# ScalarE's level exponentials ahead of the background row copies of the same level

### What does this kernel compute?

```python
def gla_chunked(q, k, v, glog, s0):
    ...
    def step(S, inp):
        qc, kc, vc, gc = inp
        bcum = jnp.cumsum(gc, axis=2)
        diff = jnp.where(causal, bcum[:, :, :, None, :] - bcum[:, :, None, :, :], -jnp.inf)
        att = jnp.einsum('bhid,bhjd,bhijd->bhij', qc, kc, jnp.exp(diff))
        o = (jnp.einsum('bhij,bhjv->bhiv', att, vc)
             + jnp.einsum('bhid,bhdv->bhiv', qc * jnp.exp(bcum), S))
        ...
```

### What does the change do?

In ScalarE's program the call of `rows` for level n moves behind the two exponentials of level n: at level n the rows of level n - 1 are done first, then the exponentials. The two value copies and the sample copy (`gtv0`, `gtv1`, `gts`) move behind the exponentials of level 0. The rows of the last level are done by the call inside `job(l, 'lv70')`, behind the key-decay exponential (L1445). TensorE's and VectorE's programs are the same.

```diff
                 A(GX[:, :, NP:T], GX[:, :, NP:T], ACT.Exp, scale=1.0 / 16.0).then_inc(ev["gla_decays"], 1)
-                for tt in range(2):
-                    read(A(TMV[:, tt, :], job(l, f'gtv{tt}')[:, 0:GW], ACT.Copy))
-                read(A(KV8[:, :], job(l, 'gts')[0:NS, :], ACT.Copy))
                 for n in range(LEVELS):
-                    rows(l, f'lv{n}1')
+                    if n == 1:
+                        for tt in range(2):
+                            read(A(TMV[:, tt, :], job(l, f'gtv{tt}')[:, 0:GW], ACT.Copy))
+                        read(A(KV8[:, :], job(l, 'gts')[0:NS, :], ACT.Copy))
+                    if n >= 1:
+                        rows(l, f'lv{n - 1}1')
                     act.wait_ge(ev["level_diff"], l * LEVELS + n + 1)
                     e, g = halves(EX[n % 2], n), halves(GSUM, n)
                     A(e[:, :, :, 0, :], e[:, :, :, 0, :], ACT.Exp, scale=1.0 / 16.0).then_inc(ev["level_exp"], 1)
```

### What did one profiled run look like?

The page is one execution under the profiler, slowest core; times in us unless marked ns, Lnnn a source line. Parts: engine busy times, 40 slices in busy tenths (PEclk is TensorE's granted clock), DMA queues, the critical chain, the costliest instruction groups (busy, mean ns, idle before and its releaser), DMA issues.

```text
span 2182.1 us, 25800 instructions
## 1 busy us (share of the span) xinstructions
PE 1952.7 (89%) x9768; PEld 1499.8 (69%) x9768; DVE 1436.2 (66%) x1368; ACT 1000.1 (46%) x1045; POOL 254.1 (12%) x191
## 2 busy tenths in 40 slices
PE   5998688889998985888699999999999999999998
PEld 2784344689986852446577777777777777777776
DVE  1299343455563894343588787887878878788786
ACT  1211321234431112220366676666666666666664
POOL 1159500000002495000000000000000000000000
PEclk9995687899999966787699999999999999999999
DMA  9569373355517691551299898997979979799893
GB/s 365 183 244 326 154 269 128 127 174 179 169 46 278 230 359 39 193 223 50 75 330 345 286 354 302 342 348 288 358 290 338 343 285 360 289 337 344 290 366 114
DMA packets 238515, 552.20 MB, mean 253 GB/s; under 512 B 14792, under 2 KB 43632, under 8 KB 234096
## 3 DMA queue, kind: packets, MB, share of 16 engines
q1 hardware_dynamic: 224736, 475.96, 61.0%
q0 software_dynamic: 5920, 70.23, 8.3%
q10 hardware_dynamic: 7792, 5.08, 0.7%
HBM read 546.16 MB, written 5.08 MB: 253 GB/s over the span
## 4 chain that ended last, share of the span: by engine, by line
PE 67%; DVE 15%; issue 6%; ACT 6%; POOL 4%; SPq 1%; DMA 1%; DVEq 0%; ACTq 0%; POOLq 0%
PE bank L796 15%; PE bank L797 14%; PE bank L798 14%; PE bank L759 4%; PE bank L1097 3%; DVE WL L1654 3%; DVE ring_high L1737 2%; ACT WH L1558 2%; POOL O L668 2%; PE bank L764 2%; PE bank L814 2%; POOL Z L670 2%; PE bank L1175 2%; PE bank L996 2%; PE bank L822 1%
## 5 line engine op out<-in xcount | busy, mean ns | idle before, releaser
L1654 DVE TENSOR_TENSOR WL<-ring_low,WH 128x2048 fp32r<-128x2048 f32 x369 | 838.8, 2290 | 278.7 <-ACT WH L1558 196.1
L1558 ACT ACTIVATE WH<-ring_low 128x2048 fp32r<-128x2048 f32 x336 | 639.6, 1923 | 259.2 <-PE bank L798 259.1
L796 PE MATMUL bank<-WH,HGH 128*128 128x512 f32 x896 | 369.7, 413 | 16.2 <-DVE WL L1654 16.2
L798 PE MATMUL bank<-WH,HGL 128*128 128x512 f32 x896 | 350.9, 392 | 0.0
L797 PE MATMUL bank<-WL,HGH 128*128 128x512 f32 x896 | 350.5, 391 | 0.0
L796 PEld LDWEIGHTS bank<-WH,HGH 128*128 128x128 f32 x896 | 169.0, 189 | 59.6 <-DVE WL L1654 23.6
L796 PE MATMUL bank<-WH,ATH 128*128 128x512 f32 x448 | 186.2, 416 | 24.4 <-DVE ATL L1654 24.4
L798 PEld LDWEIGHTS bank<-WH,HGL 128*128 128x128 f32 x896 | 168.9, 188 | 36.6
L797 PEld LDWEIGHTS bank<-WL,HGH 128*128 128x128 f32 x896 | 169.3, 189 | 32.6
L797 PE MATMUL bank<-WL,ATH 128*128 128x512 f32 x448 | 180.8, 404 | 0.0
L798 PE MATMUL bank<-WH,ATL 128*128 128x512 f32 x448 | 180.5, 403 | 0.0
(11 more groups left out here) (363 smaller groups left out, 2714.1 us busy)
## 6 DMA issues: line engine op xcount, KB each, us to landing
ring_low<-moe_w SPq DMA_DIRECT2D x336, 1024.0 KB, 6.4
ring_low<-ffn_w SPq DMA_DIRECT2D x33, 1024.0 KB, 5.3
ring_low<-w_ada SPq DMA_DIRECT2D x16, 2048.0 KB, 15.5
ring_high<-w_ada SPq DMA_DIRECT2D x8, 2048.0 KB, 17.5
ring_low<-w_in SPq DMA_DIRECT2D x7, 2048.0 KB, 17.5
ring_low<-w_out SPq DMA_DIRECT2D x4, 2048.0 KB, 11.1
ring_high<-w_in SPq DMA_DIRECT2D x3, 2048.0 KB, 8.4
C<-consts SPq DMA_DIRECT2D x1, 1170.0 KB, 18.1
```

The lines of the kernel that those rows point to most:

```text
L796: mm(out, sh, mh, start=start, stop=False)
L798: return mm(out, sl, mh, start=False, stop=stop)
L1558: A(WH[:, q % NSPLIT, :], eraw[q % NRAW], ACT.Copy).then_inc(high_ready, 1)
L1654: return tt_(out, full, high.bitcast(F32), ALU.subtract)
```

### How fast was the old version?

| | before |
|---|---|
| time, median of 3 runs | 2184.61 us (2181.31 to 2188.19) |
| profiled execution, its own time | 2183.92 us |
| its span | 2182.1 us |
| TensorE matmul busy | 1952.7 us (89%) |
| VectorE busy | 1436.2 us (66%) |
| ScalarE busy | 1000.1 us (46%) |
| the chain that ended last, by engine | PE 67%, DVE 15%, issue 6%, ACT 6%, POOL 4% |

### Did it help?

The kernel now needs 0.93% less time.

The changed kernel took 2165.79 us (median of 4 runs, 2162.38 to 2168.18) against 2186.40 us of the kernel before in the same comparison (4 runs, 2181.31 to 2189.13). The ratio is 0.9907, with a 95% interval of 0.9883 to 0.9932. By the ratio that is 20.3 us less, or 14.9 to 25.6 us by the interval. The forecast was 2176.5 us with a range of 2170.0 to 2183.5, which was 8.1 us under the 2184.61 us known then, so the gain is two and a half times the forecast one.

A forecast was written before the change was run, and what follows sets the result against it. The prediction took TensorE to set the pace in the levels: waits of 5.2 + 0.9 + 3.6 = 9.7 us, less about 1.5 us, give about 8 us off 2184.61 us, so 2176.5 us, range 2170 to 2183.5.

The forecast's parts named there:

- the exponentials needn't stand behind the rows of their own level: ScalarE, gated-linear-attention levels: exponentials need none of their level's row work, so can follow the rows of the level before.
- only TensorE's wait is on the path and not VectorE's longer one: Level 1 of layer 0: of VectorE's 7.13 us wait, only the 2.33 us TensorE stood count as gain.
- The sum of TensorE's waits for the weights, 9.7 us: Layer 0 levels 5.2 us, ahead of the first output product 0.9 us, layer 1 3.6 us; all removable.
- A deduction of 1.5 us: Estimated loss: last stretch's row copies stand behind the key-decay exponential, and VectorE's chain takes over in short levels.
- the removed waits are all that there is to gain: Levels of both layers: the change removes no work, so its gain was counted from TensorE's waits alone, 9.7 us.
- denser work would shift the stretches of lower clock and eat the gain: Opposite case: lower granted clock shifts, late row copies cost 3 us a layer; 2188 us, no separate chance stated.
- the gain would last to the end: Behind the levels: no TensorE wait on a transfer shows, so about 8 us should remain at the kernel's end.
- The 6.0 us at the output projection: TensorE's later wait, in layer 1: part of a chain said to shift as a whole, leaving the gain intact.

### Why the forecast gain was too small

The main cause of the outcome is that TensorE's waits for the level weights are gone: 5.2 us and 0.9 us in layer 0 and 3.6 us in layer 1 before, none after. TensorE's idle time in the levels of both layers fell from 17.9 to 8.1 us. What comes on top is that the same products ran faster: TensorE's busy time fell by 7.6 us, and in the traces the falls of its granted clock that followed such waits are gone with them. With the new order in layer 0 alone the kernel took 2174.14 us and in layer 1 alone 2175.97 us, against 2185.16 us. By the ratios that is 10.7 us (7.0 to 14.4) and 7.6 us (4.8 to 10.5), more than the waits of 6.1 and 3.6 us, and together nearly the 20.3 us of both.

- *That the exponentials needn't stand behind the rows of their own level, and that only TensorE's wait is on the path and not VectorE's longer one:* right. At level 1 of layer 0 VectorE still waits 5.53 us after the change, and TensorE 0.
- *The sum of TensorE's waits for the weights, 9.7 us:* right in size; the idle time in the levels fell by 9.8 us in the traces.
- *A deduction of 1.5 us, because the row copies of the last levels would stand behind the key-decay exponential and VectorE's chain would take over:* wrong. TensorE's waits for ROWS in the levels are the same before and after, 3.6 us in layer 0 and 4.6 us in layer 1, and no level's products wait for VectorE's weights. ScalarE is a whole level ahead with its exponentials, and the row copies come no later for TensorE than before.
- *That the removed waits are all that there is to gain:* this is the step that failed. It took each TensorE instruction at its old length. With the same instructions TensorE's busy time fell by 7.6 us from the levels to the output projection, 3.6 us of it in the levels of layer 0 and 2.0 us in those of layer 1, as less of the work ran at the lower granted clock. In layer 0, 3.2 us of the 3.6 are the products of levels 1 and 2 and the background products between them: 8.5 us at a clock that had fallen behind the 2.33 us wait, 5.3 us after the change. With the 1.5 us taken off without need, this is 9.1 of the 12.2 us by which the gain was under-forecast; the traces differ by 16.8 us where the times differ by 20.3, so they don't show all of the rest.
- *That denser work would shift the stretches of lower clock and eat the gain (named as the other side, at 2188 us):* the sign was wrong. In layer 0 the clock fell in the 2.33 us wait at level 1 or at most 1.5 us after it in all five traces that had this wait empty, and in none of the four without it; with the wait put back into the changed kernel the background products behind that level took 3.48 instead of 1.90 us. In layer 1 the clock fell to its lower level inside the levels in all four traces with the old order and its waits left empty, and in none of the four traces without waits. With two waits, at levels 4 and 6, put back into the changed kernel, the 16 products behind the 1.80 us wait took 3.09 instead of 1.71 us; the levels took 60.04 us, against 53.95 to 55.48 us in the four traces without waits, and over the shortest of these 3.0 us are waiting and 3.1 slower work. With the two waits filled by spare products in the kernel before, the drops were gone and the levels were 2.0 us shorter, though the weights came no earlier.
- *That the gain would last to the end:* right. The 6.0 us at the output projection stayed, and behind it the kernel has the same length within 0.5 us (1146.0 and 1146.5 us).

A page of the Trainium skill bears on this: TensorE: Matmul & The Clock Gate, section "A second HAM failure mode: psum-queue depth-cycling", says that short idle spells of TensorE between groups of matmuls, repeated, can make its clock gate swing between its two levels. The traces of layer 1 agree: idle spells of 0.9 and 1.8 us, and 16 products at 2.5 or 3.1 us instead of 1.7.

What stays open is how much of the timed gain is the clock's. The changed kernel with those two waits put back had a time ratio of 0.9935 (0.9923 to 0.9947) to the kernel before, and one with the old order at levels 5 and 7, which gave no wait back, 0.9933 (0.9913 to 0.9953). So the 6.1 us between their levels don't show between their times, and in the traces, too, they were made up again by the start of the output projection, since the run without waits had the lower clock behind the levels (81.78 us there against 75.02). Filling the waits left the time at 0.9999 (0.9984 to 1.0014) in layer 1, and filling the one at level 1 of layer 0 at 0.9994 (0.9974 to 1.0013). When the clock first rises in layer 0 also differs by itself: with the wait of 2.33 us put back there, it had risen at 272 us, in the changed kernel at 287 us, and the levels took 45.66 against 48.05 us.

### What carries over to other kernels?

Where an engine does both background work and a link of a chain that the matmuls wait for, put the link first: anything that doesn't need the background rows should not stand behind them in the program order. Price it by the wait of the bound engine, not by the longer idle time of the engine in between. Then ask what TensorE's clock does in that stretch: where the profile shows it between its two levels, a removed wait can give back slower matmuls as well. Here 9.7 us of waits went and the kernel gained 20.3 us.

### What was not expected of the hardware?

- A wait of 1.80 us between groups of matmuls, with waits of 0.89 and 0.32 us shortly before it, was followed by 16 products at half speed (3.09 instead of 1.71 us). Behind a wait of 2.33 us in another trace the next 16 products ran at nearly full speed (1.76 us) and only the 28 behind them at the lower clock (3.48 instead of 1.90 us): the clock fell 1.5 us after the wait had ended. So look past the first products behind a wait before you say that it did no harm.
- The same order has a differing clock from execution to execution: the levels of layer 0 with the old order took 57.80, 56.34 and 57.73 us, in one more trace, where the clock first rose at 272 instead of 286 to 288 us, 54.97 us. A single trace can thus be off by 3 us in this stretch without any difference in the program there.
